# Own tokens' rows copied on VectorE from the first x tile in place of a load of their own

## What was changed

The input `xq_d` and its load are gone, with ScalarE's wait and its three copies. `xq` has memory of its own. The tile that holds the own tokens is loaded and squared first, then tiles 0, 1 and 3. At the head of its list, behind two memsets, VectorE waits for that tile and copies its rows 0 to 31 into the four groups of `xq`, ahead of the mean and of the scaling in place.

```diff
+X_ORDER = [CTX // P] + [t for t in range(TILES) if t != CTX // P]
...
-def program(nc, x_d, xq_d, c_d, cst_d, rotq_d, tab_d, mask_d, gain_d, b_d, bias_d, ada_d, wk_d, wqa_d, wv_d, wo_d, wq_d, keys_d,
+def program(nc, x_d, c_d, cst_d, rotq_d, tab_d, mask_d, gain_d, b_d, bias_d, ada_d, wk_d, wqa_d, wv_d, wo_d, wq_d, keys_d,
             uv_d, out_d):
...
-        xq = place13[:, NC * D + 2 * PH * NK:NC * D + 2 * PH * NK + D]
...
+        xq = on("xq", [P, D])
...
-            for t in range(TILES):
+            for t in X_ORDER:
                 sp.dma_start(xN[:, t, :], x_d[:, t, :]).then_inc(x_loaded[t], 16)
...
             sp.wait_ge(att_done, 1)
-            sp.dma_start(xq[0:NQ, :], xq_d).then_inc(xq_loaded, 16)
             load_ada(2 * SH2 + 2, 2 * GT2)
...
-            for t in range(TILES):
+            for t in X_ORDER:
                 act.wait_ge(x_loaded[t], 16)
...
-            act.wait_ge(xq_loaded, 16)
-            for g in range(1, REP):
-                ins = nc.scalar.copy(xq[NQ * g:NQ * (g + 1), :], xq[0:NQ, :])
-            ins.then_inc(xq_copied, 1)
             act.wait_ge(yp_done, 1)
...
             v.memset(rotq[2 * NQ:P, Q_SIN:Q_END], 0.0).then_inc(rotq_set, 1)
+
+            dve.wait_ge(x_loaded[X_ORDER[0]], 16)
+            for g in range(REP):
+                ins = v.tensor_copy(xq[NQ * g:NQ * (g + 1), :], xN[0:NQ, X_ORDER[0], :])
+            ins.then_inc(xq_copied, 1)
             dve.wait_ge(xsq_done, TILES)
```

More of the change, by code:

```diff
@@ L194, in program @@
             sem, ["xq_copied", "tab_copied", "rotq_loaded", "rotq_copied", "rotq_set", "rep_ready"])
-        (c_loaded, cst_loaded, tab_loaded, mask_loaded, g1_loaded, g2_loaded, brow_loaded, g3_loaded, bias_loaded, xq_loaded, wv_loaded,
+        (c_loaded, cst_loaded, tab_loaded, mask_loaded, g1_loaded, g2_loaded, brow_loaded, g3_loaded, bias_loaded, wv_loaded,
          keys_loaded) = map(sem, [
              "c_loaded", "cst_loaded", "tab_loaded", "mask_loaded", "g1_loaded", "g2_loaded", "brow_loaded", "g3_loaded", "bias_loaded",
-             "xq_loaded", "wv_loaded", "keys_loaded"])
+             "wv_loaded", "keys_loaded"])
         ada_loaded = [sem(f"ada_loaded{k}") for k in range(RING)]
@@ L1262 @@
     x, ctx = a["x"][0], a["ctx"][0]
-    names = ["x", "xq", "c", "cst", "rotq", "tab", "mask", "gn", "b", "bias", "ada", "wk", "wqa", "wv", "wo", "wq", "keys", "uv"]
+    names = ["x", "c", "cst", "rotq", "tab", "mask", "gn", "b", "bias", "ada", "wk", "wqa", "wv", "wo", "wq", "keys", "uv"]
     maps = []
@@ L1277 @@
             "x": chunks(np.concatenate([ctx, x[order]])),
-            "xq": x[mine],
             "cst": cst,
```

## The computation

```
mod_lat = (jax.nn.silu(c) @ w_ada[l] + b_ada[l])[:, None, :]
sh1, sc1, gt1, sh2, sc2, gt2 = jnp.split(mod_lat, N_MOD, axis=-1)
h_lat = modulate(rmsnorm(x_lat, g_norm[l, 0]), sh1, sc1)
qa, ka, va, qd, kd, vd = split_projection(h_lat @ w_in[l])
...
y = merge_heads(out_a, out_d, w_out[l])
x_lat_new = x_lat + gt1 * rmsnorm(y, g_norm[l, 1])

h2 = modulate(rmsnorm(x_lat_new, g_norm[l, 2]), sh2, sc2)
x_lat_new = x_lat_new + gt2 * rmsnorm(peer_ffn(h2, peer_wq[l], peer_keys[l], peer_u[l], peer_v[l]), g_norm[l, 3])
```

## The kernel as it stood

| what | us |
|---|---|
| median of 3 runs (282.34 to 283.24) | 282.4 |
| span of the profiled execution, slowest core (6) | 282.3 |
| spans of cores 0 to 7 | 279.0, 281.8, 278.9, 281.9, 281.7, 279.5, 282.3, 278.7 |
| PE busy | 177.0 (63%) |
| VectorE busy | 123.8 (44%) |
| ScalarE busy | 60.7 (22%) |
| GpSimd busy | 54.6 (19%) |
| bytes moved by the DMA engines | 87.94 MB, mean 312 GB/s |

### Profiler output for the unedited kernel

The page is one execution under the profiler, slowest core; times in us unless marked ns, Lnnn a source line. Parts: engine busy times, 40 slices in busy tenths (PEclk is TensorE's granted clock), DMA queues, the critical chain, the costliest instruction groups (busy, mean ns, idle before and its releaser), DMA issues.

```text
span 282.3 us, 3445 instructions; the slowest of 8 cores (278.7 to 282.3 us)
## 1 busy us (share of the span) xinstructions
PE 177.0 (63%) x1318; PEld 89.4 (32%) x1318; DVE 123.8 (44%) x311; ACT 60.7 (22%) x142; POOL 54.6 (19%) x60
## 2 busy tenths in 40 slices
PE   0049699899999989999178930018847434333333
PEld 0005466686767856672022210001111000000011
DVE  0041641747352332103116059981399454454452
ACT  2523711553240340100245030020011000000000
POOL 2010400505000100000001007751067652000000
PEclk9999989999999999999959985555775555555555
DMA  6999999999996999999999998999999999999960
GB/s 137 270 351 333 334 325 347 327 335 327 320 317 240 341 297 337 305 354 316 313 362 327 345 317 299 297 309 347 334 330 353 337 331 345 346 341 339 322 233 19
DMA packets 12423, 87.94 MB, mean 312 GB/s; under 512 B 1924, under 2 KB 2212, under 8 KB 4088
## 3 DMA queue, kind: packets, MB, share of 16 engines
q1 hardware_dynamic: 7296, 53.99, 58.2%
q0 software_dynamic: 4752, 33.56, 35.1%
q10 hardware_dynamic: 360, 0.19, 0.3%
HBM read 87.59 MB, written 0.13 MB: 311 GB/s over the span
## 4 chain that ended last, share of the span: by engine, by line
PE 38%; DMA 23%; issue 22%; DVE 9%; ACT 3%; POOL 2%; SPq 1%; POOLq 0%; DVEq 0%; ACTq 0%
DMA ada<-in_ada 10%; DMA place<-in_uv,expert 9%; PE PB L1089 6%; PE PB L903 6%; PE PB L959 4%; DMA place<-in_xq 4%; PE PB L960 4%; PE PB L961 4%; PE PB L1138 3%; PE PB L1021 2%; PE PB L1121 1%; PE PB L1100 1%; PE PB L933 1%; PE PB L1031 1%; POOL place L353 1%
## 5 line engine op out<-in xcount | busy, mean ns | idle before, releaser
L1164 PE MATMUL PB<-place,bias 128*32 128x256 f32 x256 | 33.0, 608 | 65.6 <-DVE bias L859 64.6
L868 DVE CUSTOM_DVE_ANT_0 place<-place,kT 128x1024 f32<-128x1024 f32 x32 | 39.2, 1226 | 29.6 <-DMA place<-in_uv,expert 29.4
L903 PE MATMUL PB<-ada,cS 128*32 128x512 f32 x192 | 31.4, 740 | 21.2 <-DMA ada<-in_ada 21.2
L386 POOL DMA_INDIRECT place<-in_uv,expert x31 | 34.8, 1122 | 44.4 <-issue 19.5
L1164 PEld LDWEIGHTS PB<-place,bias 128*32 128x32 f32 x256 | 7.4, 138 | 90.5 <-issue 90.5
L959 PE MATMUL PB<-h_hi,wk_hi 128*128 128x512 f32 (+1 forms) x64 | 24.3, 380 | 1.0 <-DVE h_lo L589 1.0
L550 ACT ACTIVATE gelu<-dots 128x1 f32<-128x1 f32 x32 | 6.5, 203 | 82.6 <-DVE dots L868 81.4
L960 PE MATMUL PB<-h_lo,wk_hi 128*128 128x512 f32 (+1 forms) x64 | 23.1, 361 | 0.0
L961 PE MATMUL PB<-h_hi,wk_lo 128*128 128x512 f32 (+1 forms) x64 | 23.0, 359 | 0.0
L344 POOL TENSOR_TENSOR arms<-stat,mhalf 128x1 f32<-128x1 f32 x4 | 2.2, 556 | 98.4 <-DVE stat L561 98.4
L1089 PE MATMUL PB<-place 128*128 128x384 f32 (+1 forms) x64 | 17.7, 435 | 0.0
(11 more groups left out here) (175 smaller groups left out, 215.5 us busy)
## 6 DMA issues: line engine op xcount, KB each, us to landing
ada<-in_ada SPq DMA_DIRECT2D x24, 1024.0 KB, 14.9
place<-in_wq SPq DMA_DIRECT2D x4, 2048.0 KB, 23.7
place<-in_wk SPq DMA_DIRECT2D x8, 512.0 KB, 25.4
place<-in_wqa SPq DMA_DIRECT2D x2, 2048.0 KB, 24.6
place<-in_wo SPq DMA_DIRECT2D x2, 2048.0 KB, 21.8
place<-in_wv SPq DMA_DIRECT2D x1, 4096.0 KB, 16.4
place<-in_x SPq DMA_DIRECT2D x4, 512.0 KB, 9.4
place<-in_keys SPq DMA_DIRECT2D x1, 1024.0 KB, 28.1
```

Source lines behind the costliest of these rows:

```text
L386: nc.gpsimd.indirect_dma_start(out=gather_buffer(s % GBUF), out_offset=None, in_=uv_d[:, :], in_offset=bass.IndirectOffsetOnAxis(ap=expert ...
L868: v.tensor_tensor_reduce(products, gather_buffer(s % GBUF)[:, 0:D], h2, 1.0, 0.0, ALU.mult, ALU.add, accum_out=dots[:, s:s + 1]).then_inc( ...
L903: last = mm(PB[bank][groups[g], :], cS[:, c, :], ada[:, n % RING, g, :], start=(half == 0), stop=(half == 1))
L1164: last = mm(PB[4][groups[g], 0:T], wS[:, s % 4, :], gather_buffer(s % GBUF)[:, D + T * g:D + T * (g + 1)], start=(s == 0), stop=(s == SLOT ...
```

## Expected

The prediction took the DMA engines to bound the kernel: 0.39 us for the removed bytes plus 0.91 us for a closed hole make 1.3 us, so 282.3 - 1.3 + 0.1 = 281.1 us, range 280.0 to 282.4.

## Measured

Run time went down by 0.93%.

The changed kernel takes **279.99 us** (median of 4 runs, 279.72 to 280.17) against 282.69 us (282.34 to 283.24, 4 runs) before. The ratio is 0.9907, with a 95% interval of 0.9882 to 0.9933: 0.9% faster, 2.6 us by the ratio and 2.7 by the medians. The forecast was 281.1 us with 280.0 to 282.4 around it. The direction and the kind of gain were right, the size was half of what came: the time lies on the lower end of that range, and outside of 280.4 to 281.8, the range given for a hole that closes. All medians are of runs in which neither die of the chip had fallen to a lower clock; a run in which one had is some per cent longer.

What follows compares the result with a forecast made beforehand.

Steps and rivals of the forecast that it cites:

- a hole that closes: Main case: earlier gathers fill the DMA gap right behind the attention; 281.1 us, own range 280.4 to 281.8, chance 0.66.
- The bound: Whole run: DMA engines bound it; stalls of PE, VectorE or ScalarE cost only where they leave those engines without work.
- The load of 128 KB, 0.39 us: Removed own-token load in SP's queue: its bytes cost 0.39 us of the DMA engines at 337 GB/s.
- The chain behind the copies: From ScalarE's projection copy to the gathers: 8.04 us freed, first gather issued 3.7 us earlier, at about 165.6.
- What the hole is worth, 0.91 us: DMA gap behind the attention, cores 6 and 7: missing shares 1.18 and 1.14 us, times 0.39, give 0.91 us.
- The upper bound of 1.18 us: Most that closing the gap behind the attention could gain, if the neighbour core gained nothing from it: 1.18 us.
- The discount for the neighbour: Paired cores share bandwidth, so an idle core costs the pair 265 GB/s, 0.39 of its time, not 337.
- Four copies on VectorE: Head of VectorE's list: four added copies take 2.7 to 4.2 us, end by 9.4 to 10.9, and cost nothing.
- 0.1 us between span and median: Profiled span 282.3 us against a median of 282.4 before the change; 0.1 us added back to the forecast.
- Slower, because two queues at once run worse: Rival: weights and gathers overlapping after 165.6 run at 225 GB/s, net 2.4 us slower, 284.8 us; chance 0.08.
- Only the bytes: Rival: the gap behind the attention doesn't close and only the removed load's 0.39 us is gained, 282.0 us; chance 0.19.
- The chain decides: Rival: freed chain time reaches the end, 8.04 us to 274.4, or the gathers' 3.7 us lead to 278.7; chance 0.07.

Runs made afterwards that it cites:

- Experiment 2: Changed kernel with the 128 KB load back into dead memory and ScalarE waiting for it before the projection's copy, without the three copies: 283.2 us, ratio 0.991 to before.
- fourteen copies: Changed kernel with fourteen ScalarE copies of 32x1024 into dead memory ahead of the projection's copy, no load: 282.94 us, ratio 1.0021 to before.
- experiment 7: Changed kernel with one 2 MB query weight load moved ahead in SP's list: 279.41 us, ratio 0.981 to before; on another chip 279.84 us, ratio 0.9812.
- experiment 1: Changed kernel with the 128 KB load back in SP's queue, into dead memory, no engine on the path waiting for it: 283.05 us, ratio 0.9913 to before.
- experiment 9: Changed kernel with the x tiles loaded in plain order: 281.45 us, ratio 0.9885 to before, beside 282.24 us for the changed kernel.
- twenty copies: Changed kernel with twenty ScalarE copies of 32x1024 into dead memory ahead of the projection's copy, no load: 290.64 us, ratio 1.0283 to before.
- experiment 6: Changed kernel with four GpSimd memsets of 128x608 between the first experts and the first gather: 280.8 us, ratio 0.9939 to before.
- experiment 8: Kernel before with one 2 MB query weight load moved ahead in SP's list: 282.01 us, ratio 0.9885, beside 285.04 us for the kernel before.

## Afterwards

### Why the prediction was right, and where it was off

- *The bound.* Right. Experiment 2 keeps the wait at full length and loses nothing that can be told; fourteen copies reopen the hole and lose the gain; experiment 7 gains by moving a load for which no engine waits, though its gathers come earlier as well.
- *The load of 128 KB, 0.39 us.* The page has 0.14 MB less. The price is too small for experiment 1 to show; it stays a calculation.
- *The chain behind the copies.* Right on the comparable core in nearly every step: the spread at 135.47 (forecast 135.30), the shift block's end at 145.6 (145.3), the query matmuls at 150.97 (149.6), the first gather at 166.19 (165.6). The fourth query weight releases matmuls on cores 6 and 7 alone; on core 2 the clock at the start of the query matmuls takes its place. The lead as a mean over the cores was 5.2 us, not 3.7.
- *What the hole is worth, 0.91 us.* This is the step that failed. The dip was sized rightly, 0.83 us, and the forecast's own rows, added up for the pair of cores 6 and 7 from 168 to 174, give 1.0 us without any price for an idle core: 6 - 2 x (852 + 831) / 674. What I left out is the stretch behind it, in which the first gathers keep the engines busy at 299 GB/s: 1.35 us from 176 to 188. A smaller part lies ahead of the dip: from 160 to 168 us all cores together ran at 324 GB/s, 0.3 us under 337. I had looked for a low share, 2 us at a time, on two cores, and took a share near 1 for full speed. With 0.83 + 1.35 + 0.3 + 0.39 the sum is 2.9 us, beside 2.6 to 2.7 measured. It leaves out two smaller terms that nearly cancel: the 339.5 GB/s of before from 188 to 262 (0.55 us over 337), and the 342 GB/s of the changed kernel from 160 to 188 (0.44 us over 337). The upper bound of 1.18 us was wrong for the same reason, and that the range still reaches 280.0 is owed to the margin put around its cases.
- *The discount for the neighbour.* Not needed: every pair lost as a whole (the pairs moved 365 to 611 GB/s in the two windows from 168 to 172, against 674; from 170 to 172 all eight cores were under 337), and a mean over eight cores already holds what a neighbour picked up. The Trainium skill, page "HBM Reference", section "Specifications (TRN2)", says that the two cores of a domain share its bandwidth. The forecast drew from it that filling a hole is worth less than the hole; no run here tells that apart: the gain came out above the width of the dip on either core, 1.18 and 1.14 us, because of the stretch behind it.
- *Four copies on VectorE.* Right: 2.78 us, 0.70 each, at the cheap end of 2.7 to 4.2, done at 8.77, with 7.62 us of idle time behind them. The mean square is later than 14.5 on core 2 (16.39), which the prediction named as a sign of being wrong; the idle time shows that the copies aren't the cause, since it waits for the last square. Over the cores it starts at 14.9 on average, before at 14.5. *The order*: no gain, as experiment 9 shows.
- *0.1 us between span and median, and core 6 as the last core.* Wrong: there are 1.8 us around the span in the runs of the changed kernel, and core 6, at 274.0 us, is among the first to be done. The time lost little by it, since I formed a difference, but the profiled execution of before was some 1.4 us late by 160 us for reasons of its own.
- *The rivals.* "Slower, because two queues at once run worse" is refuted: while weights and gathers shared the engines of the changed kernel, from 162 to 168 us, cores 0, 3, 5 and 6 moved 326 to 345 GB/s, far above the 297 from which that rival decides. DMA queues in that stretch, core 6:

```profile
DMA packets 281, 2.07 MB, mean 345 GB/s; under 512 B 28, under 2 KB 28, under 8 KB 28
...
q1 hardware_dynamic: 213, 1.52, 73.2%
q0 software_dynamic: 67, 0.55, 28.1%
```

  "Only the bytes" falls with fourteen copies. "The chain decides" is half true: a gather that is late costs its full delay (twenty copies), but one that is early gains only until the hole is closed (5.2 us of lead brought 2.7, and 2.59 us of delay in experiment 6 cost 0.7).

### What to carry to other kernels

In a kernel that is bound by its transfers, look for stretches in which the DMA engines move less than their steady rate, by GB/s and not by the busy share alone, on all cores and including the ten microseconds behind a gap. A wait at the top of the chain is worth the part of such a hole that it opens, be it 12 us long. And a load whose memory is free can fill a hole although nobody waits for it, as long as the same queue carries the rest of the run.

### What the runs showed of the hardware that I had not expected

- *Gathers behind a hole are slow at a full share.* DMA queues from 176 to 184 us, the kernel before, core 4:

```profile
DMA packets 319, 2.34 MB, mean 293 GB/s; under 512 B 33, under 2 KB 33, under 8 KB 33
...
q0 software_dynamic: 319, 2.34, 100.6%
```

  and the changed kernel, core 2:

```profile
DMA packets 370, 2.65 MB, mean 332 GB/s; under 512 B 46, under 2 KB 46, under 8 KB 46
...
q0 software_dynamic: 370, 2.65, 100.6%
```

  The same queue alone, the same share, 293 against 332 GB/s. It goes with the hole in every trace: 299, 306 and 308 GB/s as a mean over the cores from 176 to 188 in the three kernels with a hole there (before, fourteen copies, experiment 8), 314 from 184 to 196 with twenty copies, whose hole ends later, 318 and 315 with the small ones of experiments 1 and 6 (a share of 0.96 and 0.90 from 168 to 176), 331 to 339 in the eight traces without. The cause is open. In the kernel before all cores start their gathers within 2.7 us of each other, in the changed one within 6.9, but that alone isn't it: in the second trace of experiment 7 they start within 3.4 us and move 337 GB/s, in experiment 8 within 4.2 and move 308.
- *Cores of one pair start at different rates.* In the first 16 us of the changed kernel core 0 moved 266 GB/s and core 1 228, core 2 222 and core 3 277. Before, core 6 was the slow one of its pair (222) and now it is the fast one (268). Windows of the changed kernel, cores 6 and 7:

```profile
0.00:16.00 16.00, 0.96 (x8) 0.23 (x8) 4.34 (x9) 7.57 (x15) 2.45 (x8) 1.00 0.88 268
...
0.00:16.00 16.00, 0.00 (x0) 0.00 (x0) 3.34 (x7) 6.71 (x13) 1.80 (x8) 1.00 0.85 222
```

  In both traces the four cores with the slow start end last (276.5 to 278.2 us against 272.9 to 275.2, before 281.7 to 282.3 against 278.7 to 279.5). Which core ends last thus changes from one execution to the next, and a comparison of two traces core by core compares such halves too; the mean over the cores doesn't.
